# Expert stage: where TensorE's two bodies per expert stand, when the token counts are loaded, and two orders inside an expert

## The chip, the cores and the metric

One core of a Trainium2 chip runs the whole kernel in one launch. The metric is the device time of the launch in microseconds (us). TensorE's two clock levels are 1.2 and 2.4 GHz; the profile gives the granted clock as a share of the higher one.

## The reference

The reference is one inference step of a two-layer backbone on 128 context tokens and 256 latent tokens of width 1024. Layer 0 has attention, retention and a dense SwiGLU; layer 1 has neighbourhood attention and a top-2-of-8 expert SwiGLU. The change lies in the expert part alone:

```python
logits = jnp.einsum('bld,de->ble', h, w_router)
top_v, top_i = lax.top_k(logits, TOP_K)            # 2 of 8 experts for each token
gates = jax.nn.softmax(top_v, axis=-1)
...
for e in range(N_EXPERTS):                         # w_gu[e]: 1024 x 5632, w_down[e]: 2816 x 1024
    g, u = jnp.split(h @ w_gu[e], 2, axis=-1)
    out = out + comb[..., e:e + 1] * ((jax.nn.silu(g) * u) @ w_down[e])
```

Everything is computed in float32.

## The kernel before

**Blocks.** All weights pass through as blocks of 128 partitions x 1024 columns (512 KB). An expert has `EB` = 66 of them: 44 for gate and up, in six pairs of phases (gate phase, then up phase, of 512 columns of the hidden width each; the sixth pair has 256), and 22 for the down projection. SyncE's DMA queue brings a block into one of `RM` = 11 raw buffers (`rawb`, `rawx`). ScalarE rounds it to a high part `whi` (line 503), VectorE makes the low part `wlo` = raw - `whi` (line 507), and TensorE multiplies three times for each product: high by high, low by high, high by low (lines 534 to 536). `whi` and `wlo` have three slots (`HL` = 3), so a block's conversion can start once TensorE has finished the block three before it (`pe_used`), and its load once TensorE has finished the block eleven before it.

**Inside an expert.** After each gate phase ScalarE takes silu of its sum (line 1664). After each up phase VectorE multiplies that by the up sum (`eg`, line 2157, and `og` for a few further rows, line 2158; the dict `U_END` names the block). TensorE then transposes the product, four 128 x 128 pieces (the function `turn`, line 1205), ScalarE and VectorE split the result into `eF_hi` (line 1658) and `eF_lo` (line 2150), and these are the stationary side of the down projection. The dict `TURN` says ahead of which block the transposes stand on TensorE: the last block of the next gate phase; for the sixth, the fourth block of the down projection. The fifth product is thus turned at block 41, because the sixth gate phase has only the two blocks 40 and 41.

**Two bodies per expert.** The tokens routed to each expert are gathered, and 128 of them are the rows of an expert's matmuls. Where an expert has more than 128, TensorE runs a long body, which multiplies 32 further rows (`oT`, `oF`, lines 1242 and 1260) straight from the raw blocks. The program has both bodies for each of the eight experts, written one after the other: `pe.If(n_tok < P + 1)` with the short body, `pe.Else()` with the long one. The counts come from memory: `pe.value_load` (line 1379) ahead of each `If`. In the profiled execution experts 0 and 1 take the long body, experts 2 to 7 the short one. ScalarE and VectorE run the same instructions for both.

**Ahead of the experts.** VectorE sets `routed` (line 2221) when the positions and `counts` are written, and `oh_v` when the one-hot matrix of expert 0 is. TensorE runs its gate matmuls (line 856), waits for `routed` and `oh_v`, gathers expert 0's tokens (line 1173, 48 matmuls), and loads the first count.

Of the kernel before, what the change touches and what calls it, by code (L numbers as in the profile page):

```python
# [7 lines left out]
F32 = mybir.dt.float32  # L8
# [7 lines left out]
P = 128  # L16
D = 1024
KD = D // P
T = 3
# [138 lines left out]
def build(nc, a, outs):  # L158
# [9 lines left out]
    with ExitStack() as ctx:  # L168
# [417 lines left out]

        TURN = {ph[2] + ph[3] - 1: ph[0] - 1 for ph in FF_PH if ph[1] == 0 and ph[0]}
        TURN[GB + 3] = NS - 1

        def turned_at(b, nt):  # L590

# [223 lines left out]
        def _(pe):  # L815
# [375 lines left out]
            def expert(e, more):  # L1191
# [20 lines left out]
                def begin(b):  # L1212
                    if b in GATHER and e + 1 < E:
                        pe.wait_ge(e_flo, e * NS + NS)
                        pe.wait_ge(xr_in, 16 * (e + 1))
                        turn_rows(GATHER[b]).then_inc(ga_ps, 1)
                    if b in TURN:
                        turn(TURN[b])
                    pe.wait_ge(lo_done, e * EB + (B_MOE + b + 1 + RAW))

                for s, g, j0, nb, o, n in FF_PH:
# [148 lines left out]
            gate_rows(3, 2)  # L1370
            pe.wait_ge(h_rows, T)
            pe.wait_ge(routed, 1)
            pe.wait_ge(oh_v, 1)
            for part in range(3):
                mm = gather_all(part)
                if part != 1:
                    mm.then_inc(ga_ps, 1)
            for e in range(E):
                n_tok = pe.value_load(counts[0:1, e:e + 1], min_val=0, max_val=T * P)
                with pe.If(n_tok < P + 1):  # L1380
                    expert(e, False)
                with pe.Else():
                    expert(e, True)
            pe.wait_ge(y_ev, E)
            most = pe.value_load(counts[0:1, E:E + 1], min_val=0, max_val=T * P)
            with pe.If(most < CAP + 1):
                pe.nop()
            with pe.Else():
# [14 lines left out]
        def _(act):  # L1403
# [228 lines left out]
            def expert(e):  # L1632
# [17 lines left out]
                        .then_inc(go_ev, 1)  # L1650
                for b in range(EB):
                    conv(e * EB + b + HL)
                    if b in TURN:
                        s, n = TURN[b], WIDTH[TURN[b]]
                        act.wait_ge(e_ft, e * NS + s + 1)
                        nc.scalar.activation(oF[:, 4 * s:4 * s + n // P, :],
                                             ps[:, 3, P:P + GROUPS[n] * OV].rearrange("p (c m) -> p c m", m=OV), ACT.Copy)
                        nc.scalar.activation(eF_hi[:, 4 * s:4 * s + n // P, :],
                                             ps[:, 6 + s % 2, 0:n].rearrange("p (c m) -> p c m", m=P),
                                             ACT.Copy).then_inc(e_fhi, 1)  # L1660
# [145 lines left out]
        def _(dve):  # L1806
# [331 lines left out]
            def expert(e):  # L2138
# [4 lines left out]
                        ahead_moe[0] += 1  # L2143

                for b in range(EB):
                    conv(e * EB + b + HL)
                    if b in TURN:
                        s, n = TURN[b], WIDTH[TURN[b]]
                        dve.wait_ge(e_fhi, e * NS + s + 1)
                        nc.vector.tensor_tensor(eF_lo[:, 4 * s:4 * s + n // P, :],  # L2150
                                                ps[:, 6 + s % 2, 0:n].rearrange("p (c m) -> p c m", m=P),
                                                eF_hi[:, 4 * s:4 * s + n // P, :].bitcast(F32), ALU.subtract).then_inc(e_flo, 1)
                    if b in U_END:
                        s, n = U_END[b], WIDTH[U_END[b]]
                        dve.wait_ge(pe_used, B_MOE + e * EB + b + HL)
                        dve.wait_ge(e_sg, e * NS + s + 1)
                        nc.vector.tensor_tensor(eg[:, 0:n], eg[:, 0:n], ps[:, 1, 0:n], ALU.mult)
                        nc.vector.tensor_tensor(og[:, :], og[:, :], ps[:, 3, 0:P], ALU.mult).then_inc(e_gu, 1)
                    if b in GATHER and e + 1 < E:
                        gathered(GATHER[b], e * 2 + 3 + GATHER[b])  # L2160
                conv((e + 1) * EB + HL)
# [190 lines left out]
```

## Time and profile before

| | us |
|---|---|
| median of three runs | 1877.61 (1876.18 to 1880.36) |
| the profiled execution's own time | 1873.13 |
| its span, first to last instruction | 1871.3 |
| mean granted TensorE clock | 0.953 |
| TensorE busy | 1692.5 (90%) |
| VectorE busy | 1106.9 (59%) |
| ScalarE busy | 982.3 (52%) |

The profile is of one execution. Times in its rows run from the span's first instruction. A busy TensorE is one with a matmul in flight; the bracket at the end of a row of the timeline is the idle time before it and what ended it. "issue" there stands for an engine that waited for nothing that the profile shows. An engine's name with a q, or PEldq, is its sequencer: branches, register loads and the like.

### The profile page before, as it was taken

How to read it: one execution, taken by the hardware profiler on the slowest of the kernel's cores; microseconds unless marked ns; L12 is line 12 of the kernel's file. 1: busy time of each engine (PE TensorE's matmuls, PEld its weight loads, DVE VectorE, ACT ScalarE, POOL GpSimd, SP SyncE). 2: the span in 40 equal slices, each digit the busy share in tenths (PEclk: the TensorE clock that was granted, in tenths of full speed). 3: DMA queues.
4: the chain of work that ended last, by engine and by line, in shares of the span. 5: the costliest groups of instructions: out<-in, count | busy, mean ns of one | idle time of the engine just before them, and what ended most of it. 6: DMA issues, size and time to landing. Idle time of an engine off the chain costs nothing.

```text
span 1871.3 us, 26719 instructions
## 1 busy us (share of the span) xinstructions
PE 1692.5 (90%) x10020; PEld 1280.6 (68%) x10021; DVE 1106.9 (59%) x1373; ACT 982.3 (52%) x1395; POOL 143.0 (8%) x222
## 2 busy tenths in 40 slices
PE   5999798999997998988999999998989989898990
PEld 3678477888886874576675666776767767677770
DVE  2234754433425426834655565787878878787883
ACT  3443434333223335634555555776767767676771
POOL 3000003000002304201000000000000000000002
PEclk8999799999998999998999999999999999999995
DMA  9763548644333537632877877998989999998973
GB/s 317 240 212 112 181 146 282 223 123 127 115 120 119 145 120 240 213 127 95 268 225 247 243 237 233 331 333 308 349 305 361 329 324 329 327 333 297 358 258 117
DMA packets 190696, 438.27 MB, mean 234 GB/s; under 512 B 15472, under 2 KB 34992, under 8 KB 190560
## 3 DMA queue, kind: packets, MB, share of 16 engines
q1 hardware_dynamic: 176640, 394.31, 62.3%
q0 software_dynamic: 13920, 42.03, 6.9%
q8 instruction: 99, 1.62, 0.3%
q14 instruction: 37, 0.30, 0.1%
HBM read 411.19 MB, written 25.11 MB: 233 GB/s over the span
## 4 chain that ended last, share of the span: by engine, by line
PE 80%; DVE 7%; ACT 5%; issue 4%; DMA 3%; POOL 0%; DVEq 0%; SPq 0%; ACTq 0%; POOLq 0%
PE ps L534 23%; PE ps L535 21%; PE ps L536 21%; PE ps L1242 3%; DVE wlo L507 2%; ACT whi L503 2%; PE ps L831 2%; PE ps L1260 1%; PE ps L869 1%; PE ps L1205 1%; DMA rawb<-in_mod_w 1%; DMA rawb<-in_ev_w_in 1%; PE ps L856 1%; PE ps L973 1%; DVE a_neg L1980 1%
## 5 line engine op out<-in xcount | busy, mean ns | idle before, releaser
L507 DVE TENSOR_TENSOR wlo<-rawb,whi 128x1024 fp32r<-128x1024 f32 x288 | 348.2, 1223 | 161.2 <-ACT whi L503 159.2
L503 ACT ACTIVATE whi<-rawb 128x1024 fp32r<-128x1024 f32 x288 | 303.9, 1061 | 155.7 <-PE ps L536 80.0
L534 PE MATMUL ps<-whi,eT_hi 128*128 128x512 f32 (+1 forms) x768 | 312.3, 407 | 39.9 <-issue 28.3
L507 DVE TENSOR_TENSOR wlo<-rawx,whi 128x1024 fp32r<-128x1024 f32 x240 | 289.6, 1223 | 90.0 <-ACT whi L503 88.6
L484 DVE TENSOR_TENSOR wlo<-rawb,whi 128x1024 fp32r<-128x1024 f32 x128 | 158.1, 1236 | 308.1 <-ACT whi L479 307.1
L503 ACT ACTIVATE whi<-rawx 128x1024 fp32r<-128x1024 f32 x240 | 252.7, 1061 | 109.5 <-PE ps L536 52.1
L479 ACT ACTIVATE whi<-rawb 128x1024 fp32r<-128x1024 f32 x128 | 135.6, 1059 | 323.4 <-PE ps L536 266.1
L535 PE MATMUL ps<-wlo,eT_hi 128*128 128x512 f32 (+1 forms) x768 | 294.3, 383 | 1.1 <-issue 1.1
L536 PE MATMUL ps<-whi,eT_lo 128*128 128x512 f32 (+1 forms) x768 | 292.7, 381 | 0.0
L534 PE MATMUL ps<-whi,hT_hi 128*128 128x512 f32 (+1 forms) x672 | 260.6, 388 | 11.6 <-DVE hT_lo L1842 10.4
L535 PE MATMUL ps<-wlo,hT_hi 128*128 128x512 f32 (+1 forms) x672 | 255.7, 381 | 0.0
L536 PE MATMUL ps<-whi,hT_lo 128*128 128x512 f32 (+1 forms) x672 | 255.7, 381 | 0.0
L534 PEld LDWEIGHTS ps<-whi,eT_hi 128*128 128x128 f32 x768 | 149.8, 195 | 103.9 <-issue 44.9
L536 PEld LDWEIGHTS ps<-whi,eT_lo 128*128 128x128 f32 x768 | 149.8, 195 | 29.6 <-issue 1.4
L535 PEld LDWEIGHTS ps<-wlo,eT_hi 128*128 128x128 f32 x768 | 150.4, 196 | 19.2
L534 PEld LDWEIGHTS ps<-whi,hT_hi 128*128 128x128 f32 x672 | 127.6, 190 | 42.9 <-issue 18.7
L534 PE MATMUL ps<-whi,eF_hi 128*128 128x512 f32 x352 | 145.9, 414 | 0.1
L536 PEld LDWEIGHTS ps<-whi,hT_lo 128*128 128x128 f32 x672 | 127.4, 190 | 24.3
L535 PEld LDWEIGHTS ps<-wlo,hT_hi 128*128 128x128 f32 x672 | 127.6, 190 | 22.7
L535 PE MATMUL ps<-wlo,eF_hi 128*128 128x512 f32 x352 | 139.3, 396 | 0.0
L536 PE MATMUL ps<-whi,eF_lo 128*128 128x512 f32 x352 | 139.1, 395 | 0.0
L534 PEld LDWEIGHTS ps<-whi,eF_hi 128*128 128x128 f32 x352 | 66.2, 188 | 35.4 <-issue 13.6
(297 smaller groups left out, 1857.1 us busy)
## 6 DMA issues: line engine op xcount, KB each, us to landing
rawb<-in_od_moe_w_gu SPq DMA_DIRECT2D x192, 512.0 KB, 5.9
rawx<-in_od_moe_w_gu SPq DMA_DIRECT2D x160, 512.0 KB, 5.9
rawb<-in_mod_w SPq DMA_DIRECT2D x96, 512.0 KB, 5.7
rawb<-in_od_moe_w_down SPq DMA_DIRECT2D x96, 512.0 KB, 5.1
rawx<-in_od_moe_w_down SPq DMA_DIRECT2D x80, 512.0 KB, 4.9
rawb<-in_ev_ffn_w_gu SPq DMA_DIRECT2D x44, 512.0 KB, 3.6
rawb<-in_od_w_qkv SPq DMA_DIRECT2D x24, 512.0 KB, 3.7
rawb<-in_ev_w_in SPq DMA_DIRECT2D x22, 512.0 KB, 4.9
```

The source lines that it names most:

```text
L479: nc.scalar.activation(whi[:, r, :], rawb[:, s, :], ACT.Copy).then_inc(hi_done, 1)
L484: nc.vector.tensor_tensor(wlo[:, r, :], rawb[:, s, :], whi[:, r, :].bitcast(F32), ALU.subtract).then_inc(lo_done, 1)
L503: nc.scalar.activation(whi[:, moe_slot(i), :], moe_raw(j), ACT.Copy).then_inc(hi_done, 1)
L507: nc.vector.tensor_tensor(wlo[:, moe_slot(i), :], moe_raw(i % EB), whi[:, moe_slot(i), :].bitcast(F32), ALU.subtract).then_inc(lo_done, 1)
L534: nc.tensor.matmul(out, l_hi, r_hi, start=start, stop=False)
L535: nc.tensor.matmul(out, l_hi, r_lo, start=False, stop=False)
L536: return nc.tensor.matmul(out, l_lo, r_hi, start=False, stop=stop)
L831: mm = nc.tensor.matmul(ps[32 * g:32 * (g + 1), bank, 0:2 * P], cs[:, k, :], raw[:, 2 * P * g:2 * P * (g + 1)], start=(k == 0), stop=(k == ...
L856: mm = nc.tensor.matmul(ps[:, gate_bank(gi, p), 2 * P * c:2 * P * (c + 1)], ident[:, 32 * g + kind:32 * g + kind + 1].to_broadcast([P, P]) ...
L869: mm = nc.tensor.matmul(out, x[:, t, k * P:(k + 1) * P], dgx[:, t, :], start=True, stop=True)
L973: nc.tensor.matmul(ps[:, u, 0:hi - lo], qT[r, i % 2, t * P:(t + 1) * P], kT[r, sl, lo:hi], start=True, stop=True).then_inc(at_s, 1)
L1242: mm = nc.tensor.matmul(ps[q * OV:(q + 1) * OV, 2 + g, 0:P], oT[:, k, :], moe_raw(b)[:, c:c + P], start=(k == 0), stop=(k == KD - 1))
```

## The change

Four things are altered, all in the expert stage. (1) The short bodies of the eight experts now stand one behind the other on TensorE, and the eight long bodies behind the last short one; a long body is entered by the conditional branch ahead of the short body and ends in a branch back to the next expert's. (2) The eight counts and their maximum are loaded once, ahead of the gather, into registers. (3) On VectorE the two multiplications after an up phase come ahead of the next low part; before they came behind it. (4) The fifth turn is moved from block 41 to block 42, the first block of the sixth up phase, on all three engines (`EXPERT_TURN`).

```diff
+        SHORT = FF_PH[2 * (NS - 1)]
+        EXPERT_TURN = {b + 1 if b == SHORT[2] + SHORT[3] - 1 else b: s for b, s in TURN.items()}
...
-                    if b in TURN:
-                        turn(TURN[b])
+                    if b in EXPERT_TURN:
+                        turn(EXPERT_TURN[b])
...
             pe.wait_ge(h_rows, T)
             pe.wait_ge(routed, 1)
+            n_tok = [pe.value_load(counts[0:1, e:e + 1], min_val=0, max_val=T * P) for e in range(E)]
+            most = pe.value_load(counts[0:1, E:E + 1], min_val=0, max_val=T * P)
             pe.wait_ge(oh_v, 1)
             for part in range(3):
                 mm = gather_all(part)
                 if part != 1:
                     mm.then_inc(ga_ps, 1)
+            at = []
             for e in range(E):
-                n_tok = pe.value_load(counts[0:1, e:e + 1], min_val=0, max_val=T * P)
-                with pe.If(n_tok < P + 1):
+                at.append(nc.cur_bb)
+                pe.br_cond(n_tok[e] < P + 1, f"pe_few{e}", f"pe_many{e}")
+                with nc.body(f"pe_few{e}", valid_engines=[mybir.EngineType.PE]):
                     expert(e, False)
-                with pe.Else():
+                    pe.br(f"pe_next{e}")
+                nc.switch_bb(f"pe_next{e}")
+            pe.br("pe_all")
+            for e in range(E):
+                with nc.body(f"pe_many{e}", parent=at[e], valid_engines=[mybir.EngineType.PE]):
                     expert(e, True)
+                    pe.br(f"pe_next{e}")
+            nc.switch_bb("pe_all")
             pe.wait_ge(y_ev, E)
-            most = pe.value_load(counts[0:1, E:E + 1], min_val=0, max_val=T * P)
...
                 for b in range(EB):
                     conv(e * EB + b + HL)
-                    if b in TURN:
-                        s, n = TURN[b], WIDTH[TURN[b]]
+                    if b in EXPERT_TURN:
+                        s, n = EXPERT_TURN[b], WIDTH[EXPERT_TURN[b]]
                         act.wait_ge(e_ft, e * NS + s + 1)
...
                 for b in range(EB):
-                    conv(e * EB + b + HL)
-                    if b in TURN:
-                        s, n = TURN[b], WIDTH[TURN[b]]
-                        dve.wait_ge(e_fhi, e * NS + s + 1)
-                        nc.vector.tensor_tensor(eF_lo[:, 4 * s:4 * s + n // P, :],
-                                                ps[:, 6 + s % 2, 0:n].rearrange("p (c m) -> p c m", m=P),
-                                                eF_hi[:, 4 * s:4 * s + n // P, :].bitcast(F32), ALU.subtract).then_inc(e_flo, 1)
                     if b in U_END:
                         s, n = U_END[b], WIDTH[U_END[b]]
                         dve.wait_ge(pe_used, B_MOE + e * EB + b + HL)
                         dve.wait_ge(e_sg, e * NS + s + 1)
                         nc.vector.tensor_tensor(eg[:, 0:n], eg[:, 0:n], ps[:, 1, 0:n], ALU.mult)
                         nc.vector.tensor_tensor(og[:, :], og[:, :], ps[:, 3, 0:P], ALU.mult).then_inc(e_gu, 1)
+                    conv(e * EB + b + HL)
+                    if b in EXPERT_TURN:
+                        s, n = EXPERT_TURN[b], WIDTH[EXPERT_TURN[b]]
+                        dve.wait_ge(e_fhi, e * NS + s + 1)
+                        nc.vector.tensor_tensor(eF_lo[:, 4 * s:4 * s + n // P, :],
+                                                ps[:, 6 + s % 2, 0:n].rearrange("p (c m) -> p c m", m=P),
+                                                eF_hi[:, 4 * s:4 * s + n // P, :].bitcast(F32), ALU.subtract).then_inc(e_flo, 1)
```

On TensorE, before, this stands where a short body ends and where the long body behind it ends (`eF` is the down projection, `eT` the next expert's first block, `xro` the turned further rows of a long body):

```order
L534 MATMUL ps<-whi,eF_hi 128x512
L535 MATMUL ps<-wlo,eF_hi 128x512
L536 MATMUL ps<-whi,eF_lo 128x512
L1380 UNCONDITIONAL_BRANCH
L1187 MATMUL ps<-keep,xro 128x32 [waits xro_in]
...
L1260 MATMUL ps<-rawx,oF 32x256 x4
L1382 UNCONDITIONAL_BRANCH
L1379 TENSOR_LOAD counts
L1379 ISA x2
L1380 COMPARE_AND_BRANCH
L534 MATMUL ps<-whi,eT_hi 128x512 [waits lo_done,ga_lo]
```

And now, at the end of a short body, and further down between two long bodies:

```order
L534 MATMUL ps<-whi,eF_hi 128x512
L535 MATMUL ps<-wlo,eF_hi 128x512
L536 MATMUL ps<-whi,eF_lo 128x512
L1388 UNCONDITIONAL_BRANCH
L1385 COMPARE_AND_BRANCH
L534 MATMUL ps<-whi,eT_hi 128x512 [waits lo_done,ga_lo]
...
L1262 MATMUL ps<-rawx,oF 32x256 x4
L1394 UNCONDITIONAL_BRANCH
L1189 MATMUL ps<-keep,xro 128x32 [waits xro_in]
```

The branch at a short body's end leaped over a whole long body; now its target is the row behind it. The long body's branch had its target right behind it; now that lies among the short bodies.

Ahead of the gather for expert 0, TensorE now has the nine loads (before, line 1173 stood right behind line 856):

```order
L858 MATMUL ps<-mqg,keep 128x256
L1375 TENSOR_LOAD counts [waits routed,h_rows]
L1375 ISA x2
L1375 TENSOR_LOAD counts
L1375 ISA x2
...
L1376 TENSOR_LOAD counts
L1376 ISA x2
L1175 MATMUL ps<-oh,h 128x160 [waits oh_v]
L1175 MATMUL ps<-oh,h 128x160 x23
L1385 COMPARE_AND_BRANCH
```

Eight loads for the experts and one for the maximum moved from behind the bodies to a place ahead of all of them.

On VectorE, before, around the fifth and sixth products of an expert (`wlo` is a block's low part):

```order
L507 TENSOR_TENSOR wlo<-rawx,whi 128x1024 [waits hi_done] x4
L2157 TENSOR_TENSOR eg<-eg,ps 128x512 [waits e_sg,pe_used]
L2158 TENSOR_TENSOR og<-og,ps 128x128
L507 TENSOR_TENSOR wlo<-rawx,whi 128x1024 [waits hi_done]
L2150 TENSOR_TENSOR eF_lo<-ps,eF_hi 128x512 [waits e_fhi]
L507 TENSOR_TENSOR wlo<-rawb,whi 128x1024 [waits hi_done] x3
L2157 TENSOR_TENSOR eg<-eg,ps 128x256 [waits e_sg,pe_used]
```

And now, in the same place:

```order
L507 TENSOR_TENSOR wlo<-rawx,whi 128x1024 [waits hi_done] x3
L2161 TENSOR_TENSOR eg<-eg,ps 128x512 [waits e_sg,pe_used]
L2162 TENSOR_TENSOR og<-og,ps 128x128
L507 TENSOR_TENSOR wlo<-rawx,whi 128x1024 [waits hi_done] x2
L507 TENSOR_TENSOR wlo<-rawb,whi 128x1024 [waits hi_done]
L2167 TENSOR_TENSOR eF_lo<-ps,eF_hi 128x512 [waits e_fhi]
L507 TENSOR_TENSOR wlo<-rawb,whi 128x1024 [waits hi_done]
L2161 TENSOR_TENSOR eg<-eg,ps 128x256 [waits e_sg,pe_used]
```

The fifth multiplication passed one low part, and two more low parts than before lie between it and the fifth `eF_lo`.

## Rows read from the trace of the kernel before

**Rows 1.** The page: the chain that ended last, by engine.

```profile
PE 80%; DVE 7%; ACT 5%; issue 4%; DMA 3%; POOL 0%; DVEq 0%; SPq 0%; ACTq 0%; POOLq 0%
```

**Rows 2.** Busy time by stretch, a long and a short expert: columns as headed.

```profile
core 0: us, PE busy (x) PEld busy (x) DVE busy (x) ACT busy (x) POOL busy (x), PEclk, DMA share, GB/s
1029.00:1179.00 150.00, 148.99 (x1344) 96.95 (x1344) 89.03 (x86) 78.61 (x93) 3.57 (x7) 1.00 0.77 238
1179.00:1286.00 107.00, 98.01 (x454) 77.27 (x451) 89.30 (x88) 80.52 (x98) 3.57 (x7) 0.99 0.97 346
```

**Rows 3.** Waits, 1179 to 1823: total us, times, longest.

```profile
PE ps L534 <- issue: 26.8, 5, 5.7
PE ps L1205 <- DVE og L2158: 11.0, 6, 1.8
```

**Rows 4.** TensorE's timeline, expert 3 to 4: start, us, instruction, idle before.

```profile
1389.41 0.40 PE L536 MATMUL ps<-whi,eF_lo 128*128 128x512 f32 x1
1395.44 0.77 PE L534 MATMUL ps<-whi,eT_hi 128*128 128x512 f32 x1 [5.63 <-issue]
...
1400.46 0.39 PE L534 MATMUL ps<-whi,eT_hi 128*128 128x512 f32 x1
1400.69 0.39 PE L535 MATMUL ps<-wlo,eT_hi 128*128 128x512 f32 x1
```

**Rows 5.** Lines 1380, 1382: TensorE's branches, ns min/median/max, starts: all, then single boundaries.

```profile
L1380 PEldq COMPARE_BRANCH  x14: 70/3648/6272, 869.9 to 1824.9; - x14
...
L1380 PEldq COMPARE_BRANCH  x2: 73/3159/6245, 1388.1 to 1395.0; - x2
...
L1380 PEldq COMPARE_BRANCH  x1: 4006/4006/4006, 1025.3 to 1025.3; - x1
...
L1380 PEldq COMPARE_BRANCH  x1: 3429/3429/3429, 1824.9 to 1824.9; - x1
...
nothing on L1382; most used: ['L534', 'L535', 'L536', 'L1242', 'L831', 'L670', 'L1260', 'L1005', 'L502', 'L503', 'L507', 'L675', 'L869', 'L1205', 'L669', 'L982', 'L973', 'L658', 'L674', 'L1533', 'L1123', 'L478', 'L479', 'L484', 'L1050']
```

**Rows 6.** Line 1379: the loads of a count, ns min/median/max, starts.

```profile
L1379 PEldq TENSOR_LOAD <-counts x8: 298/308/495, 869.0 to 1721.8; - x8
```

**Rows 7.** TensorE's timeline, long expert 0 to 1, and 1 to short expert 2.

```profile
1026.74 0.64 PE L1260 MATMUL ps<-rawx,oF 128*32 128x256 f32 x8
1029.35 0.68 PE L1187 MATMUL ps<-keep,xro 32*128 32x32 f32 x8 [1.97 <-issue]
...
1178.57 0.64 PE L1260 MATMUL ps<-rawx,oF 128*32 128x256 f32 x8
1179.14 0.51 PE L534 MATMUL ps<-whi,eT_hi 128*128 128x512 f32 x1
...
1184.55 0.40 PE L536 MATMUL ps<-whi,eT_lo 128*128 128x512 f32 x1
1185.14 0.50 PE L534 MATMUL ps<-whi,eT_hi 128*128 128x512 f32 x1 [0.20 <-DVE wlo L507]
```

**Rows 8.** Timelines around the fifth turn of expert 3, TensorE, then VectorE.

```profile
1350.54 0.28 PE L536 MATMUL ps<-whi,eT_lo 128*128 128x256 f32 x1
1352.65 0.66 PE L1205 MATMUL ps<-keep,eg 128*128 128x128 f32 x4 [1.84 <-DVE og L2158]
...
1350.58 1.23 DVE L507 TENSOR_TENSOR wlo<-rawx,whi 128x1024 fp32r<-128x1024 f32 x1 [0.63 <-ACT whi L503]
```

**Rows 9.** Busy time by stretch: around expert 4's fifth turn, expert 3's down projection.

```profile
1460.00:1470.00 10.00, 8.71 (x50) 7.97 (x51) 6.39 (x8) 5.74 (x9) 0.00 (x0) 0.83 0.64 206
...
1380.00:1390.00 10.00, 9.80 (x43) 7.45 (x41) 8.78 (x8) 7.53 (x8) 0.00 (x0) 1.00 1.05 393
```

**Rows 10.** Timelines ahead of expert 0, VectorE and TensorE.

```profile
859.93 0.06 DVE L2221 MEMSET first<- 128x1 f32 x1
864.90 6.68 PE L1173 MATMUL ps<-oh,h 128*128 128x160 f32 x48
874.08 0.47 PE L534 MATMUL ps<-whi,eT_hi 128*128 128x512 f32 x1 [2.49 <-DVE eT_lo L2291]
```

## The prediction

> **What bounds the kernel now.** I read the page's chain first: 80% of the span is TensorE's own work [rows 1], so the end moves only with what TensorE does or waits for. Then the busy times by expert: a long expert keeps TensorE busy for 148.99 of 150 us at full clock, a short one for only 98.01 of 107, with VectorE at 89.30 and the DMA engines at 0.97 [rows 2]. So the idle time is in the six short experts, and the wait list says what it is: five waits "issue" of 26.8 us, where no engine is being waited for, and six waits for VectorE's `og` of 11.0 us [rows 3].
>
> The first kind sits between short experts. From 3 to 4 TensorE stands still for 5.63 us [rows 4], and its sequencer's rows say why: the branch that ends the short body starts at 1388.1 and lasts 6.245 us, the longer of the two rows there [rows 5]. It leaps over a long body. The compare ahead of a short body, which is not taken, costs 73 ns. So a taken branch to somewhere else is dear: 3.43 us when the weight stream is over, 4.01 us in the long experts (DMA share 0.77), up to 6.27 us in the short ones [rows 2, 5]; I read the spread as the instructions' own transfer queueing among the weights. Between long experts 0 and 1 the 4.01 us branch, into the `Else`, leaves a gap of 1.97 us, and from long 1 to short 2 there is none [rows 7].
>
> **The clock** has its part. After the 5.63 us gap the next twelve matmul steps, from 1395.44 to 1400.46, take 5.02 us, where 12 x 0.23 = 2.8 is the pace at 2.4 GHz [rows 4]: 2.2 us more, since most of them run at 1.2 GHz. The 1.97 us gap has no such tail.
>
> **What goes: the gaps.** Six of eight experts now end in a branch to the next row. Line 1380 was passed by eight compares and six ends of short bodies, and has 14 records; line 1382, the end of a long body whose target was the next row, was passed twice and has none [rows 5], and TensorE lost nothing there between 1 and 2 [rows 7]. So I price a branch to the next row at nothing and the compare at 0.07 us on a sequencer that is ahead. [...]
>
> Gaps saved: 26.8 us. What is late instead is seen at the one boundary without a gap, 1 to 2: ScalarE has expert 1's results to read out, so block 3's low part comes late; TensorE's step from 1184.55 to 1185.14 is 0.59 instead of 0.23, and the matmul behind it 0.1 longer [rows 7], say 0.5 us. Five times that is 2.5. Net 24.3.
>
> The clock's tail: five of them. The other four have 8 to 12 slow matmuls, so 2.0 us on average: 10.0.
>
> **What goes: the fifth turn.** At block 41 TensorE stands from 1350.54 to 1352.65, of which 0.12 is the matmul's own step: 2.0 us [rows 8]. VectorE first makes a low part for which it waits on ScalarE (1350.58), only then the multiplications. With these ahead of it, and the turn behind one more block, `eg` is ready well before TensorE asks for it. On ScalarE the fifth `oF` and `eF_hi` pass one high part, on VectorE `eF_lo` two low parts; the down projection asks for them some 20 blocks later, so that costs nothing. Six times 2.0 is 12.0. What comes in its place: ScalarE and VectorE had used the pause to catch up, and the sixth silu (waiting for block 42) now shares that space; I put 0.2 us per expert, 1.0 in all. Net 11.0. Beside the turn of expert 4 the granted clock is 0.83 over 10 us [rows 9], that is a third of them at the lower level, or 1.7 us lost; three of the six turns show it, so 5.0 more. For the two long experts the same wait is small, 0.7 us each: 1.5. In the first four products of an expert TensorE does not wait for the multiplication, so the order on VectorE is worth nothing there: it fills time in which VectorE waited for ScalarE, and a low part delayed by it would cost at most tenths. Bounds for this whole part: 8 (the stall half moved on) to 18; I take 17.5, nearest to the rows.
>
> **What it costs: the loads.** Nine loads now stand between the gates and the gather. One is 0.31 us [rows 6], but with its two register instructions a load fills the sequencer from the branch's end (1388.1 + 6.245) to the compare at 1395.0, 0.65 us [rows 5]; the first is 0.2 slower. 9 x 0.65 + 0.2 = 6.1. `routed` is set at 859.9, and the gather starts at 864.90 because the gates before it end then [rows 10]; so the loads start when the gather did and push it by all of it. Behind the gather stands expert 0's first block, and nothing else hides it. Queued behind them are the gather, its two evictions on ScalarE and VectorE and the first block, and these engines have nothing else to do. TensorE sits idle for these 6 us, so I add the tail of the clock to the gather: 2.0. The branch into the long body started behind the one load after the gather; it now starts earlier by one load and no longer ends last: minus 0.4. Sum 7.7; bounds 2.8 (9 x 0.31, no tail) to 9.
>
> **What it costs: long bodies far away.** Expert 0 still enters by one taken branch. From 0 to 1 there are now two taken ones, back and out again. The sequencer is ahead by what the old gap shows: 0.65 load + 4.01 branch - 1.97 = 2.7 us. New gap 2 x 4.0 - 2.7 = 5.3, 3.4 more than now, and as long as those that have the clock's tail, 2.0: 5.4. From 1 to 2 there is one taken branch instead of none: 4.0 - 2.7 = 1.3, no tail. Sum 6.7; bounds from 3.43 us a branch (3) to 6.27 (14, with both tails).
>
> **Sum**, against the profiled execution's own 1873.13 us (span 1871.3): 24.3 + 10.0 + 17.5 = 51.8 saved, 7.7 + 6.7 = 14.4 lost: -37.4, or 1835.7. That execution lies 4.5 us under the median of the runs, 1877.61, so the median should come to 1840. A short expert then takes some 99.5 us (107 less a gap's 5.6 and the turn's 2.0), in which 66 x 0.524 = 34.6 MB of weights and 1.3 MB of token rows come: 361 GB/s. The down projection already draws 393 GB/s over 10 us [rows 9].
>
> **Rivals.**
>
> *The weight stream becomes the bound.* For it: a share of 0.97 at 346 GB/s over a whole short expert, and 1.05 in the down projection [rows 2, 9]; the gaps were its time to catch up. Against: 393 GB/s without a wait. If 346 is all that can be kept up, a short expert's 35.9 MB take 103.8 us, 4.3 more than my 99.5, six times: 26 less saved, 1866.
>
> *A branch to the next row fetches again.* For it: no record of such a branch with a duration, only the lack of one. Then the five gaps stay, less one load each, 5 x 0.65, with the tails: 34.3 - 3.3 = 31 less saved, 1871. [...]
>
> *Far branches cost by distance; slower than before.* The long bodies lie some 3500 instructions away in the built order; the branches of this trace leap over one body, 440 to 520. Four are taken: into 0, back, into 1, back. Each us more on one costs 4 us in all, so from 4.0 + 37.4/4 = 13 us a branch the change loses; at 16 us it is 1888. Against: on equal leaps the price goes from 3.43 to 6.27 with the traffic [rows 5], so it is the transfer, not the way.
>
> **How the numbers follow.** The forecast holds 0.75: its own range is 1831 (loads and branches at their low bounds, 2.8 + 3 instead of 14.4) to 1858 (both at their high bounds, 8.6 more, and 9.5 less from the turn). The weight stream 0.10, the fetch at the next row 0.07, the far branches 0.05, and 0.03 for no change from anything else. The likeliest gives 1840; the range 1828 to 1866 takes in the forecast, with 3 us for the spread of the medians, and the weight stream. About 0.2% is what a measurement here can tell from no change. The fetch case lies 0.35% under the time before, so a third of it counts as the same: faster 0.89, the same 0.05, slower 0.06.
>
> **What would show it.** Right: no "issue" gap on TensorE between experts 2 to 7, and full clock there; line 1385 with seven rows of under 0.1 us and two of 4; the gather 6 us later behind its gates; a gap of some 5 us between 0 and 1, one of 1 to 2 us behind 1; no wait of the transposes for `og`. Wrong: gaps of 4 us and more at the short boundaries (fetch), ScalarE's `whi` waiting on DMA (weights), line 1394 with rows above 7 us (distance), or 2 us waits for `wlo` at blocks 43 to 46 (the fifth turn's stall moved on).

## The result and the profile after

The changed kernel takes 1822.91 us (median of 4 runs, 1820.91 to 1825.04) against 1877.52 for the kernel before beside it (1876.18 to 1880.36): a ratio of 0.9707, 95% interval 0.9691 to 0.9724. That is 54.6 us less, where 37.4 were forecast; 1822.91 lies under the range's low end of 1828. The profiled execution of after took 1825.04 us (span 1823.2, granted clock 0.962), 48.1 less than that of before.

The chain by engine hardly moved [rows 1]; on the page of after it reads:

```profile
PE 80%; DVE 7%; ACT 5%; DMA 4%; issue 3%; POOL 0%; SPq 0%; DVEq 0%; ACTq 0%; POOLq 0%
```

What changed is the idle time. Busy times of a long expert, of a short one, of the stretch from expert 4's sixth gate phase over its fifth turn (at 1445.12), and of expert 3's down projection, after the change (columns as in [rows 2]; the last two answer [rows 9]):

```profile
1030.00:1180.00 150.00, 150.00 (x1328) 97.79 (x1328) 87.49 (x84) 77.97 (x93) 3.57 (x7) 0.98 0.76 234
1283.00:1382.00 99.00, 97.20 (x451) 76.74 (x450) 88.03 (x87) 78.68 (x96) 3.58 (x7) 1.00 1.00 362
1443.00:1453.00 10.00, 9.98 (x66) 8.54 (x65) 9.13 (x12) 8.02 (x11) 0.00 (x0) 1.00 0.95 330
1370.00:1380.00 10.00, 10.00 (x45) 7.87 (x43) 8.80 (x8) 7.67 (x8) 0.00 (x0) 1.00 1.04 395
```

A short expert is down from 107 us to 99 with TensorE busy for 97.2 of them, the clock is 1.00, beside the fifth turn too (0.83 before), and the DMA engines are busy all the time at 362 GB/s (361 was the forecast's figure). Waits of TensorE from 1183 to the end, where [rows 3] had 26.8 us of "issue" and 11.0 for `og`:

```profile
PE ps L534 <- DVE wlo L507: 10.2, 35, 0.3
PE ps L534 <- issue: 1.7, 1, 1.7
```

The short waits for the low part `wlo` are not new: before, they came to 9.1 us in 31 over the stretch of [rows 3].

The boundary of two short experts, where [rows 4] had a gap of 5.63 us and a slow stretch behind it, is no longer to be seen in TensorE's timeline; one matmul follows the other by 0.23 us:

```profile
1381.38 0.40 PE L536 MATMUL ps<-whi,eF_lo 128*128 128x512 f32 x1
1381.61 0.40 PE L534 MATMUL ps<-whi,eT_hi 128*128 128x512 f32 x1
```

The branches, as in [rows 5]: line 1385 (the compare ahead of an expert) over all, then at the boundary 0 to 1; line 1394 (the way back from a long body); line 1388 (from the last short body over the long ones):

```profile
L1385 PEldq COMPARE_BRANCH  x8: 65/69/3840, 874.0 to 1678.0; - x8
...
L1385 PEldq COMPARE_BRANCH  x1: 250/250/250, 1029.0 to 1029.0; - x1
...
L1394 PEldq COMPARE_BRANCH  x2: 3993/4414/4834, 1024.1 to 1178.7; - x2
...
L1388 PEldq COMPARE_BRANCH  x1: 3532/3532/3532, 1776.3 to 1776.3; - x1
```

Five of the six short ends leave no record; the sixth, which leads over the long bodies, is the one row of line 1388. The far branches into long body 0 and back from either long body take 3.84, 4.83 and 3.99 us, what far ones took before [rows 5]. One thing is not as forecast: of the two branches into long bodies, the second takes 0.25 us, not 4.

TensorE's timeline after, for 0 to 1 and 1 to 2 [rows 7], then for the fifth turn of expert 3 [rows 8], with VectorE's row for `og`:

```profile
1026.26 0.64 PE L1262 MATMUL ps<-rawx,oF 128*32 128x256 f32 x8
1029.33 0.97 PE L1189 MATMUL ps<-keep,xro 32*128 32x32 f32 x8 [2.44 <-issue]
...
1180.86 0.64 PE L1262 MATMUL ps<-rawx,oF 128*32 128x256 f32 x8
1183.18 0.47 PE L534 MATMUL ps<-whi,eT_hi 128*128 128x512 f32 x1 [1.68 <-issue]
...
1344.28 0.28 DVE L2162 TENSOR_TENSOR og<-og,ps 128x128 f32<-128x128 f32 x1
...
1345.94 0.60 PE L1207 MATMUL ps<-keep,eg 128*128 128x128 f32 x4
```

`og` is ready by 1344.56, 1.4 us before TensorE comes to the turn. The gap 0 to 1 is 2.44 us (5.3 forecast), that of 1 to 2 is 1.68 (1.3 forecast).

Ahead of expert 0, answering [rows 6] and [rows 10]: the loads on the sequencer, then the gather and the first expert matmul.

```profile
L1375 PEldq TENSOR_LOAD <-counts x8: 293/302/493, 861.1 to 866.0; - x8
...
867.27 9.32 PE L1175 MATMUL ps<-oh,h 128*128 128x160 f32 x48 [4.22 <-issue]
878.37 0.50 PE L534 MATMUL ps<-whi,eT_hi 128*128 128x512 f32 x1 [1.78 <-DVE eT_lo L2302]
```

Eight loads go from 861.1 to 866.0, 0.70 us apart; the gather behind them waits 4.22 us and then lasts 9.32 where it lasted 6.68.

**Where the time went.** The program was profiled twice before the change (the second time as e1 below) and twice after it (e10). By stage, from the starts of matmuls in TensorE's timeline, each pair with its mean difference:

| stage | before | after | difference | forecast |
|---|---|---|---|---|
| up to the last gate block's first matmul | 858.53, 855.04 | 856.56, 852.55 | -2.2 | 0 |
| from there to expert 0's first matmul | 15.55, 13.99 | 21.81, 20.75 | +6.5 | +7.7 |
| expert 0 | 152.92, 152.73 | 148.15, 148.15 | -4.7 | -0.75 |
| end of expert 0 to start of expert 2 | 152.14, 154.88 | 156.66, 153.83 | +1.7 | +6.0 |
| expert 2's first to expert 7's last matmul | 647.09, 647.11 | 594.43, 594.43 | -52.7 | -50.3 |
| from there to the end | 45.02, 45.49 | 45.64, 45.55 | +0.3 | 0 |

The sum is -51.1. In both pairs the six short experts repeat to 0.02 us (in e4 and e11, one kernel too, they differ by 1.1); what scatters within a pair lies nearly all ahead of them.

### The profile page after: what moved, and what is told of

Same layout as the page of the kernel before. It is cut to its first block, busy times and chain, and to the rows that moved or that the text cites. A ratio compares the mean times of both kernels' runs of the same rounds, so it can differ in the third digit from the quotient of the medians.

```text
span 1823.2 us, 26716 instructions
## 1 busy us (share of the span) xinstructions
PE 1679.7 (92%) x10020; PEld 1270.2 (70%) x10021; DVE 1109.7 (61%) x1373; ACT 979.6 (54%) x1395; POOL 145.5 (8%) x222
## 4 chain that ended last, share of the span: by engine, by line
PE 80%; DVE 7%; ACT 5%; DMA 4%; issue 3%; POOL 0%; SPq 0%; DVEq 0%; ACTq 0%; POOLq 0%
PE ps L534 23%; PE ps L535 21%; PE ps L536 21%; PE ps L1244 3%; DVE wlo L507 3%; ACT whi L503 2%; DMA rawb<-in_mod_w 2%; PE ps L833 2%; PE ps L871 1%; PE ps L1262 1%; PE ps L1207 1%; DMA rawb<-in_ev_w_in 1%; PE ps L858 1%; DVE a_neg L1991 1%; PE ps L975 1%
## 5 line engine op out<-in xcount | busy, mean ns | idle before, releaser
L534 PE MATMUL ps<-whi,eT_hi 128*128 128x512 f32 (+1 forms) x768 | 307.3, 400 | 13.7 <-DVE wlo L507 10.2
L535 PE MATMUL ps<-wlo,eT_hi 128*128 128x512 f32 (+1 forms) x768 | 288.6, 376 | 0.0
L536 PE MATMUL ps<-whi,eT_lo 128*128 128x512 f32 (+1 forms) x768 | 287.6, 374 | 0.0
L534 PEld LDWEIGHTS ps<-whi,eT_hi 128*128 128x128 f32 x768 | 145.1, 189 | 77.3 <-DVE wlo L507 38.8
L536 PEld LDWEIGHTS ps<-whi,eT_lo 128*128 128x128 f32 x768 | 145.4, 189 | 27.5
L535 PEld LDWEIGHTS ps<-wlo,eT_hi 128*128 128x128 f32 x768 | 145.8, 190 | 18.4
```

Source lines behind the costliest of these rows:

```text
L534: nc.tensor.matmul(out, l_hi, r_hi, start=start, stop=False)
L535: nc.tensor.matmul(out, l_hi, r_lo, start=False, stop=False)
L536: return nc.tensor.matmul(out, l_lo, r_hi, start=False, stop=stop)
```

## Experiments

**e1: the kernel before, profiled once more** (no edit).

> The kernel before, profiled once more. Of the 54.6 us between the medians, 48.1 lie between the two profiled executions. Theory 1: the far branches of the short boundaries differ from run to run with the traffic, so the five issue gaps (26.8 us in the first profile) and the clock's tails are what makes runs of before differ; this profile then has gaps of some 27 to 35 us and a span longer by the same. Rival: the runs differ elsewhere (ahead of the experts, in the first 860 us); then the gaps stay within 1 us of 26.8 and the start of the gates moves.

Measured: 1871.02 us, span 1869.2. Against the first profile of before, the six short experts take the same to 0.02 us (table above), as does the end to 0.5; the difference of 2.1 us comes from ahead of the gates (3.5 less), from there to expert 0 (1.6 less) and from around expert 1 (2.7 more). TensorE's five issue gaps sum to 26.6 us (26.8 in the first profile), so the rival holds: where one profile lies against the median says nothing of the six short experts.

**e2: layout and loads alone** (parts 1 and 2 of the change, put into the kernel before; both orders stay as they were).

```diff
+            n_tok = [pe.value_load(counts[0:1, e:e + 1], min_val=0, max_val=T * P) for e in range(E)]
+            most = pe.value_load(counts[0:1, E:E + 1], min_val=0, max_val=T * P)
...
-                n_tok = pe.value_load(counts[0:1, e:e + 1], min_val=0, max_val=T * P)
-                with pe.If(n_tok < P + 1):
+                at.append(nc.cur_bb)
+                pe.br_cond(n_tok[e] < P + 1, f"pe_few{e}", f"pe_many{e}")
+                with nc.body(f"pe_few{e}", valid_engines=[mybir.EngineType.PE]):
                     expert(e, False)
...
```

The rest of the edit places the long bodies behind the short ones, as in the changed kernel.

> Parts 1 and 2 alone: the short bodies behind one another, the long ones behind them, counts loaded once; both orders inside an expert as before. Theory: it takes the five gaps and their tails (34.3 us) and pays some 7.5 us ahead of expert 2: 27 to 31 us faster than before, ratio 0.983 to 0.986. Rival (costs as forecast, 14.4): 20 us faster, ratio 0.989. The waits of the transposes for og stay, 11 us in six.

Measured: 1843.13 us (1838.48 to 1847.45), ratio 0.9836 [0.9809, 0.9863] to before at 1875.29. From expert 2 to the last of 7 it takes 612.06 us, 35.0 less than before; gaps and clock tails were put at 24.3 + 10.0 = 34.3. Expert 0 lasts 148.87, 4 us less than before, so that gain belongs to the layout or to the loads (e4 tells which). TensorE's waits for `og`, from 1190 to 1760, are those of before:

```profile
PE ps L1205 <- DVE og L2167: 11.0, 6, 1.8
```

**e3: the two orders alone** (parts 3 and 4, in the old layout); the diff is against the changed kernel.

```diff
-            n_tok = [pe.value_load(counts[0:1, e:e + 1], min_val=0, max_val=T * P) for e in range(E)]
...
-                at.append(nc.cur_bb)
-                pe.br_cond(n_tok[e] < P + 1, f"pe_few{e}", f"pe_many{e}")
-                with nc.body(f"pe_few{e}", valid_engines=[mybir.EngineType.PE]):
+                n_tok = pe.value_load(counts[0:1, e:e + 1], min_val=0, max_val=T * P)
+                with pe.If(n_tok < P + 1):
                     expert(e, False)
...
-                with nc.body(f"pe_many{e}", parent=at[e], valid_engines=[mybir.EngineType.PE]):
+                with pe.Else():
                     expert(e, True)
...
```

> Parts 3 and 4 alone: multiplications ahead of the next low part, fifth turn one block on; bodies and loads as before. Theory: the six waits for og go, 11 us, with three tails of the clock, 5 us, and 1.5 us in the long experts: 14 to 18 us faster, ratio 0.990 to 0.9925; the five gaps stay at some 27 us. Rival: the stall only moves on to the low parts of blocks 43 to 46: 8 us or less, ratio 0.996 or more.

Measured: 1853.2 us (1851.47 to 1857.1), ratio 0.9888 [0.9866, 0.991]. Experts 2 to 7 take 631.43 us, 15.7 less than before, and 17.6 less where they come on top of e2 (612.06 to 594.43); the prediction had 16.0 there. Expert 0 stays at 152.35. So in this stage the two halves of the change add up within 2 us, and each is as large as forecast within 2 us. The 1.9 us between 15.7 and 17.6 is about one slow turn: in e2 the clock is 0.83 over 10 us beside the fifth turn of four experts, before beside that of three. The time itself fell by 21 us (ratio 0.9888), more than the 14 to 18 expected; the profiled execution was the slowest of the six, and where the other 5 us lie no profile shows.

**e4: each count loaded just ahead of its branch,** in the changed kernel; the maximum is loaded at the end.

```diff
-            n_tok = [pe.value_load(counts[0:1, e:e + 1], min_val=0, max_val=T * P) for e in range(E)]
...
             for e in range(E):
+                n_tok = pe.value_load(counts[0:1, e:e + 1], min_val=0, max_val=T * P)
                 at.append(nc.cur_bb)
```

> The changed kernel, but each count is loaded just ahead of its branch, and the maximum at the end; no row of nine loads ahead of the gather. Theory: the nine loads cost little on balance, since the clock's tail that they put on the gather is one that expert 0's first blocks had before: 1 to 2 us faster than the changed kernel, ratio to before 0.969 to 0.970. Rival (the forecast's price of 7.7): 7 us faster than the changed kernel, ratio 0.967. In both the loads between short bodies are hidden by the sequencer's lead of 2 us and more.

Measured: 1818.22 us (1815.13 to 1819.94), ratio 0.9697 [0.9673, 0.9722]. From the last gate block expert 0 starts after 14.23 us in place of 21.81, and expert 2 after 319.89 in place of 326.62: 6.7 us earlier. The ratio is the one that my theory named, but its reason, that expert 0 got shorter through the loads, does not hold in this profile: expert 0 lasts 148.12 here too, with the loads apart, so its gain is the layout's. How much of the 6.7 us reaches the end is taken up again in e11.

**e5: the long bodies in the opposite order.**

```diff
-            for e in range(E):
+            for e in reversed(range(E)):
                 with nc.body(f"pe_many{e}", parent=at[e], valid_engines=[mybir.EngineType.PE]):
```

> The changed kernel with the eight long bodies placed in the opposite order behind the short ones (expert 7's first, expert 0's last), so that expert 1's long body no longer stands right behind expert 0's. Theory (code that stands right behind what runs has been loaded already): the branch into expert 1's long body, 0.25 us in the changed kernel, costs 3.5 to 5 us like the other far ones, the gap from expert 0 to 1 goes from 3.7 to 6.5 to 8.5 us, and the time is 3 to 6 us above the changed kernel's, 1826 to 1829. Rival (the branch was short for another reason, and a far branch costs the same wherever it goes): the gap stays at 3.7 +- 0.5 and the time within 2 us of 1822.9. On expert 0: if long bodies at the end free it of the stop behind its first three matmuls in any order, it lasts 148 to 149 us again; if that hung on where its code lay, it can be 152 to 153 as in the kernel before.

Measured: 1829.37 us (1826.21 to 1832.32), ratio 0.9762 [0.9743, 0.9781]. The branch into long body 1 and the matmul behind it:

```profile
L1385 PEldq COMPARE_BRANCH  x1: 5715/5715/5715, 1027.6 to 1027.6; - x1
...
1033.35 1.05 PE L1189 MATMUL ps<-keep,xro 32*128 32x32 f32 x8 [7.46 <-issue]
```

0.25 us has become 5.7, the gap 2.44 us 7.46, and the time a little more than the theory's 1826 to 1829. The order alone was altered, and with it the way to the two bodies: long body 0, now the last of the eight, is entered in 3.64 us (3.84 in the changed kernel), so a longer way is not the cause. The DMA queue that moves instructions shows what is. The page lists it as follows, first of before, then of after (packets, MB, share); in the trace each packet has 16384 bytes:

```profile
q8 instruction: 99, 1.62, 0.3%
...
q8 instruction: 90, 1.47, 0.3%
```

The same list over the branch of 0.25 us (after, 1029.0 to 1029.3), which has no row of that queue, and over the one of 5.7 us (e5, 1027.5 to 1033.3):

```profile
q1 hardware_dynamic: 25, 0.05, 47.6%
...
q1 hardware_dynamic: 273, 0.52, 28.3%
q8 instruction: 2, 0.03, 3.0%
```

So the rows fit the theory: in the changed kernel, with no packet in the 0.25 us of the branch, the code behind long body 0 had already come when the branch went to it, and in e5, with two packets in the 5.7 us, it was still to come. No row says which instructions a packet holds. Expert 0 lasts 148.18 again.

**e6: layout and fifth turn, VectorE's order as before. e7: layout and VectorE's order, the turn at block 41 as before.** The first diff is e6's, the second e7's, both against the changed kernel.

```diff
-                    if b in U_END:
...
                     conv(e * EB + b + HL)
...
+                    if b in U_END:
...
```

```diff
-        EXPERT_TURN = {b + 1 if b == SHORT[2] + SHORT[3] - 1 else b: s for b, s in TURN.items()}
+        EXPERT_TURN = dict(TURN)
```

> The changed kernel with VectorE's gate multiplications back behind the conversion of the low part, so layout, loads and the fifth turn one block on are left. Theory (the prediction's: the fifth turn's place alone is worth 17.5 us): from expert 2's first matmul to expert 7's last it takes 594 to 597 us (changed kernel 594.4, without both 612.1), the waits of L1207 for og are gone, and the time is 1823 to 1826. Rival (VectorE's order carries half or more of it): experts 3 to 7 last 100.5 to 102 us, 603 to 610 in sum, and the time is 1831 to 1840.

> The changed kernel with the fifth turn put back by one block, so layout, loads and VectorE's new order are left. Theory (the turn's place alone carries the gain): the wait for og before the fifth turn stays at 1.3 to 1.8 us per expert with the low clock behind it, from expert 2 to the last of expert 7 it takes 609 to 612 us, and the time is 1837 to 1843. Rival (VectorE's order alone makes og early enough, by the 1 us or so of one conversion): 595 to 603 us and a time of 1824 to 1832, so that each half would do most of it by itself.

Measured: e6 1827.42 us (1821.02 to 1833.4), ratio 0.9744 [0.9723, 0.9766]; e7 1822.75 us (1818.96 to 1825.51), ratio 0.9729 [0.9712, 0.9746]. Experts 2 to 7 take 597.31 us in e6 and 595.47 in e7, against 612.06 with neither and 594.43 with both. So the turn alone gives 14.8, VectorE's order alone 16.6, both 17.6: either does most of it. VectorE's rows at the fifth turn of expert 3 show why, first of e6, then of e7:

```profile
1349.59 1.23 DVE L507 TENSOR_TENSOR wlo<-rawx,whi 128x1024 fp32r<-128x1024 f32 x1 [0.65 <-ACT whi L503]
...
1351.34 0.28 DVE L2169 TENSOR_TENSOR og<-og,ps 128x128 f32<-128x128 f32 x1
```

```profile
1335.82 0.68 DVE L2161 TENSOR_TENSOR eg<-eg,ps 128x512 f32<-128x512 f32 x1
1336.42 0.28 DVE L2162 TENSOR_TENSOR og<-og,ps 128x128 f32<-128x128 f32 x1
```

In e6 `og` still stands behind a low part that waited for ScalarE, and is ready at 1351.6; TensorE comes to the turn one block later and waits 0.39 instead of 1.84. In e7 it is ready at 1336.70, and the turn at block 41 starts at 1336.76 with no wait in the list. The last 1.0 us that the later turn adds is less than the times of such runs can tell; it stands in the stage of the profile. So the theory of e7, that the turn's place alone carries the gain, is refuted, and that of e6 holds for most of it only; the prediction had priced the two together.

**e8: the kernel before, its expert code moved on by 39 instructions that are never reached.**

```diff
             for e in range(E):
                 n_tok = pe.value_load(counts[0:1, e:e + 1], min_val=0, max_val=T * P)
+                if e == 0:
+                    here = nc.cur_bb
+                    pe.br_cond(n_tok < 1, "pe_pad", "pe_go")
+                    with nc.body("pe_pad", parent=here, valid_engines=[mybir.EngineType.PE]):
+                        for _ in range(12):
+                            pe.value_load(counts[0:1, 0:1], min_val=0, max_val=T * P)
+                        pe.br("pe_go")
+                    nc.switch_bb("pe_go")
```

> The kernel before with 12 value loads that are never reached (39 instructions with their branches) placed ahead of expert 0's branch on TensorE, so that all the expert code lies that much further on; a compare that is never taken is added. Theory (the stop of 1.5 to 2.1 us behind the first three matmuls of expert 0, in all three profiles with the old layout, is the arrival of the next piece of code and hangs on where the long body lies): the stop is gone from that place, expert 0 lasts 148 to 150 us in place of 152.4 to 152.9, and the time is 2 to 5 us below the kernel before. Rival (the stop belongs to the old layout's branch or to the data, not to the position): a stop of 1.5 to 2.1 us behind the third matmul again, expert 0 at 152 to 153, and the time within 2 us of the kernel before.

Measured: 1869.55 us (1866.23 to 1876.98) beside before at 1875.81, ratio 0.9977 [0.9963, 0.999], which is 4.3 us. TensorE's timeline at the start of expert 0, first of before, then of e8:

```profile
874.69 0.63 PE L536 MATMUL ps<-whi,eT_lo 128*128 128x512 f32 x1
876.85 0.80 PE L534 MATMUL ps<-whi,eT_hi 128*128 128x512 f32 x1 [1.53 <-issue]
877.45 0.63 PE L535 MATMUL ps<-wlo,eT_hi 128*128 128x512 f32 x1
```

```profile
871.54 0.39 PE L536 MATMUL ps<-whi,eT_lo 128*128 128x512 f32 x1
871.77 0.40 PE L534 MATMUL ps<-whi,eT_hi 128*128 128x512 f32 x1
```

In all three profiles with the old layout (before, e1, e3) TensorE stops behind the same third matmul, for 1.53, 2.12 and 1.79 us, while no engine is waited for; in e8 the stop is gone and expert 0 lasts 148.85. The granted clock over the first 8 us of expert 0 goes with it:

```profile
874.00:882.00 8.00, 6.39 (x32) 3.75 (x36) 2.53 (x10) 1.47 (x4) 5.06 (x5) 0.57 0.57 192
```

```profile
871.00:879.00 8.00, 8.00 (x72) 5.30 (x72) 3.83 (x11) 3.51 (x6) 5.30 (x5) 1.00 0.63 208
```

So about 4 us hung on where the long body of expert 0 lay in the program, not on what it does. The instruction queue bears that out. It has one packet in each of these two stretches, before from 874.0 to 876.8 and e8 from 871 to 874:

```profile
q8 instruction: 1, 0.02, 2.1%
...
q8 instruction: 1, 0.02, 1.9%
```

In the trace it starts 0.4 us behind expert 0's first matmul in both (874.50 and 871.40). In the old layout TensorE stands still until 1.2 to 1.4 us after that packet has ended (875.45 to 876.85 in before); in e8 it is busy for 8.00 of the 8.00 us, so it has instructions left to run in the meantime. That the third matmul was the last of the piece already there is the reading that fits; no row says which instructions a packet holds. The edit also puts one more compare, of 0.24 us, ahead of the branch, and no run has that compare without the shift. A second stop, of 1.1 to 1.2 us behind the first matmul of expert 3, is in the same three profiles and gone in e8 too.

**e9: each count ahead of its branch (as e4), and ScalarE converts one high part before it takes silu.**

```diff
                     if b in G_END:
                         s, n = G_END[b], WIDTH[G_END[b]]
+                        conv(e * EB + b + 1 + HL)
                         act.wait_ge(pe_used, B_MOE + e * EB + b + 1 + HL)
                         nc.scalar.activation(eg[:, 0:n], ps[:, 0, 0:n], ACT.Silu)
```

> The changed kernel with each count loaded just ahead of its branch, and with ScalarE converting the next block's high part ahead of the two silu of a gate phase, in place of behind them. Theory (TensorE's some 35 waits of 0.3 us for the low part, 9.8 us in sum in the trace with the counts loaded one by one, come from a high part that waits behind silu): most of them go, an expert takes 97.5 to 98.5 us, and the time is 6 to 12 us below 1818.2, 1806 to 1812. Rival (the weights' transfers hold the pace by now: between 1276 and 1475 of that trace the DMA engines were busy all the time at 362 to 364 GB/s): an expert stays at 98.9 to 99.2 us, the waits only change their place, and the time is 1816 to 1820. Second rival (silu comes too late for VectorE's multiplications): waits for og come back, and the time is 1822 or more.

Measured: 1811.11 us (1808.62 to 1814.33), ratio 0.9677 [0.9654, 0.97] to before at 1874.48. TensorE's waits for the low part from 1190 to 1760 were 9.5 us in 33 (e4); now:

```profile
PE ps L534 <- issue: 1.5, 6, 0.3
PE ps L534 <- DVE wlo L507: 1.0, 5, 0.2
```

```profile
1283.00:1382.00 99.00, 98.21 (x454) 77.23 (x453) 89.05 (x88) 79.54 (x96) 3.58 (x7) 1.00 1.01 367
```

Short experts 3 to 6 take 98.1 to 98.5 us where they took 99.0 to 99.2. The theory holds; a DMA share of 1.01 did not hold the pace at 362 GB/s, since 367 were drawn with no wait of ScalarE for a transfer. The waits in the six short experts fell by 7.6 us against e11, the six experts by 3.7 only; what took the other half is not shown. It is the fastest version of this study, and beats both kernels. By stage its profile explains 6.8 of the 12.2 us to e11 (2.75 ahead of expert 2, 3.66 behind it, 0.4 at the end).

**e10 and e11: the changed kernel and e4's, side by side on one chip** (no new edit).

> The changed kernel once more, beside the next run on the same chip. Theory (nine loads together cost what the profiles showed, 6.7 us ahead of expert 2, of which 1.0 comes back later): it lies 4 to 7 us above the kernel with the loads one by one. Rival (the two profiles differed by where they happened to fall): it lies within 2 us of it. Its expert 0 lasts 148 to 149 us, and the branch into expert 1's long body 0.2 to 0.3 us, as in its first profile.

> The changed kernel with each count loaded just ahead of its branch, once more, for the comparison with the run before it. Theory: 4 to 7 us below the changed kernel on the same chip, with the first expert matmul 13.5 to 15 us behind the start of the last gate block (21 to 22 in the changed kernel). Rival: within 2 us of it.

Measured: 1824.02 us (1817.13 to 1828.94), ratio 0.9747 [0.9723, 0.9771], and 1823.35 (1817.6 to 1824.83), ratio 0.9733 [0.9709, 0.9757]. By the medians the theory falls: 0.7 us, where e4 had stood 4.7 under the changed kernel's first runs. By the profiles the loads do push expert 0 back, 20.75 us behind the gates in place of 13.90, but the two long experts give part of it back: in e11 they last 149.67 and 149.66 us, with the granted clock at 0.79 over the first 8 us of each, in e10 148.15 and 148.17 with the clock at 1.00, and expert 2 starts only 3.2 us earlier. (In e4, the same kernel as e11, they lasted 148.1 and 149.7.) What nine loads together cost is open between 0.7 and 6.7 us; that they delay the gather and expert 0's start by some 7 is shown twice. The 0.25 us branch is there again in e10.

## Why the prediction was wrong

The direction and the large terms were right; three steps on the other side of the sum were not.

- **Gaps and clock tails, 34.3:** right. e2 measured 35.0. The clock's two levels are there in TensorE's timeline of before behind the 5.63 us gap: from 1396.50 to 1399.50 the granted clock is 0.50 and the 128x512 matmuls start 0.43 us apart, from 1400.50 to 1402.50 it is 1.00 and they start 0.23 apart. (512 columns in 0.427 us are 1.2 a ns, and 512 in 0.23 us are 2.2; the levels of 1.2 and 2.4 GHz are an estimate from the first, a column taken for a cycle.) The branch to the next row leaves no record at five of the six short ends of the changed kernel, and from 3 to 4 one matmul starts 0.23 us after the other, so its price of nothing holds; neither the weights nor a fetch at the next row took the place of the gaps; both rivals are out: the DMA share is 1.00, yet TensorE's list has no wait at a boundary of short experts, and ScalarE's none for a transfer.
- **Fifth turn, 17.5 with 1.5 of it in the long experts:** 17.6 in the short ones on top of e2 and 15.7 on top of before (e3), where 16.0 stood. The size was right within 2. What carries it was not told apart in the prediction; its sentence that VectorE's order "is worth nothing there" was about the first four products, but at the fifth the order alone is worth 16.6 (e7).
- **"Long bodies far away", 6.7:** the first failed step. "From 0 to 1 there are now two taken ones": two are taken, but the second went to code right behind the first body and took 0.25 us. Priced at 4.0, it was near nothing; e5 put the 4 us and more back. (The sign "seven rows of under 0.1 us and two of 4" has one row too many: line 1385 is passed eight times.) Together with expert 1's own length this stage cost 1.7 instead of 6.0.
- **"Expert 0 still enters by one taken branch":** the second failed step, by leaving out. It took the entry as unchanged. The trace of before had a stop of 1.53 us behind expert 0's third matmul and the clock at 0.57 behind it, and I did not ask what held it. The new layout removes it: expert 0 is 4.7 us shorter, 4.0 of them not forecast. In e8, with the old code moved on, the stop is gone as well.
- **Loads, 7.7:** the delay of expert 0's start is 6.5 in the mean of the pairs. The size holds there; whether all of it reaches the end is open (0.7 to 6.7, e4, e10 and e11).
- **"That execution lies 4.5 us under the median of the runs ... so the median should come to 1840":** the third failed step. The sum was 1835.7; the 4.5 was where one execution fell in a spread that later reached from 1866 to 1880, and nothing made it hold for the changed kernel, whose first profile was the slowest of its four. Without it the forecast would have been 12.8 too high instead of 17.1.
- **The range** stopped at 1828 because the two costs were let down to 5.8 us and no lower. The layout's side could give something back at expert 0, and that end was missing. From the forecast's -37.4 to the stages' -51.1 it is 4.3 us at the long bodies, 4.0 at expert 0, 2.4 in the short experts, 1.2 at the loads and 2.2 ahead of the gates, where the change alters nothing, less 0.3 at the end. The further 3.5 us to -54.6 are within the scatter of the runs, 1866 to 1880 before and 1817 to 1829 after; no profile shows where they lie.

Distance, the slower rival, is refuted: the far branches of the new layouts take 3.3 to 5.7 us, no more than those over one body [rows 5], and in e5 the farthest body took 3.64. The prediction's reading of the spread, instructions that queue among the weights, is borne out by the instruction queue's packets in the two traces: each far branch between bodies has one in it that takes 0.9 to 1.2 us and ends 1.4 to 1.5 us ahead of the branch's own end. What differs is when it starts: 1.0 us into the branch when the weight stream is over, 1.5 to 2.5 us at the long bodies, 2.6 to 3.7 us between short experts before.

## What to carry to other kernels

Where a loop over cases has a short and a long body, let the common path run straight on (a far branch took 3.3 to 6.3 us here, one to the next row left no record), and place next to each other the long bodies that follow each other in time (the branch into the second took 0.25 us, and 5.7 in e5). A stop "issue" a few instructions behind a taken branch (1.5 to 2.1 us here, gone in e8) can belong to where the code lies: look at the packets of the instruction queue there, shift the code and look again before building on it. When an engine's result is late for another, try first to move its instructions ahead of a conversion that waits; moving the consumer as well gained only 1.0 us of 17.6 here.

## What the runs showed that I had not expected

- A taken branch cost 0.25 us into code that stood right behind what had just run (in all eight profiles with the bodies in this order), and 5.7 us into the same body elsewhere. The first had no instruction packet in it, the second two.
- Thirty-nine instructions that never run made the kernel before 0.23% faster (interval 0.1 to 0.37%).
- In the changed kernel and in e11 a long expert's length came in steps: 148.1 to 148.2, 149.7 and 150.9 us, with the granted clock over its first 8 us at 1.00, 0.79 and 0.57 (e10's expert 0 and 1; e11's; the first profile of after, expert 1). The same code gave 150.9 in one profile and 148.2 in another, after a wait of 2.44 and of 1.74 us; e5's expert 1 lay between, 149.9 at 0.74.
